# A two-layer decoder trunk with an expert mixer: token tile 0 ahead of tile 1, its key scores one group ahead, and the first expert group ahead of tile 1's last attention units and output projection

## The chip, the cores and the metric

One core of a Trainium2 chip runs the whole program. The metric is the device time of one execution in microseconds (us). TensorE does the matrix products, ScalarE the activation functions and many copies out of PSUM, VectorE the elementwise work and the top-k searches, GpSimd (POOL) issues the gathers, and SyncE (SP) issues the plain loads.

## The reference

Two layers act on x of 256 tokens by 1024 features. Each has two sub-layers, and each sub-layer normalises x (RMS) and applies a shift, a scale and a gate that come from a conditioning vector c through `ada_w` (1024 x 6144).

```
h   = rmsnorm(x, norm1_g) * (1 + scale1) + shift1
p   = h @ w_in                      # 1024 x 2584: convolution, RWKV-7 and attention inputs
mix = [conv(p), rwkv7(p), nsa(p)]   # 256 + 256 + 512 features, 8 attention heads
x   = x + gate1 * (mix @ w_out)
h   = rmsnorm(x, norm2_g) * (1 + scale2) + shift2
q   = h @ wq                        # 8 heads of 256, each half scored against 128 keys
s1, s2 = q[:, :128] @ k1.T, q[:, 128:] @ k2.T
e   = the 16 best of the 16 x 16 sums of the two top-16 lists   # of 16384 experts
gw  = softmax(of their scores)
hid = u[e] . h ;  act = gelu(hid) * gw
x   = x + gate2 * sum_k act_k * v[e_k]
```

So each token of each layer reads 8 x 16 = 128 rows of the table u and 128 rows of v, 4 KB each, at places that are known only once its scores are. A last RMS norm follows layer 2.

## The kernel before

The 256 tokens are T = 2 tiles of P = 128. A layer is one block in which each engine has its own program, and the engines meet through semaphores. An engine takes its instructions in the order written, so one that waits holds back all that stand behind it on that engine.

**Opening.** SP streams 512-column chunks of `ada_w` (2.1 MB each) into a ring of two slots (`wring`). For each of the first four chunks VectorE folds five of the eight 128-row blocks with the conditioning vector into one (`reduce_chunk`, L840 to L851), TensorE multiplies the other three and adds the fold and the bias (`modulation`, L1286 to L1305). The result is a row repeated on all partitions, so each modulated tile costs VectorE two passes of 1024 columns (`normed`, L827). Then come the transposes, and the first product with `w_in` (L1323).

**Input projection.** `w_in` goes through the same ring. VectorE meanwhile does the 31-tap convolution (L887) and the RWKV preparation. Six further `ada_w` chunks (`EARLY`) are loaded by SP into `scratch` and folded by VectorE; their modulations stand on TensorE at L1427 and in the schedule.

**Mixing.** The order of this stage is one list, `SCHEDULE` (L1811 to L1821), which TensorE, ScalarE and VectorE all walk: `level`/`join` (the triangular inverse of RWKV in six levels), `attend`/`turn` (16 attention units, k = 0 to 17 with a lag of two: units 0 to 7 are tile 0's heads, 8 to 15 tile 1's), `chunk`/`update` (the RWKV state in four chunks), the group norms, and the last two modulations. Up to two attention units stand beside each level and one beside each chunk.

**Output projection and queries.** L1657 to L1674 hold tile 0's two halves, then tile 1's, 64 products in all. VectorE adds them to x (L1154, L1155), norms, and TensorE transposes. Head 0's query products for tile 0 come first (L1734), its scores (L1738), and then VectorE's `choose(0, 0)` (L1170 to L1206), which finds the first 16 experts of each token.

**Experts.** A group is 8 of a token's 128 experts for one tile, so a layer has NG = 32 groups, 16 for each tile. For group g, POOL copies the indices (L513) and issues 8 gathers of u rows and 8 of v rows, 128 rows of 4 KB each (L507). `u_ring` and `v_ring` have 8 places each and lie in `scratch`, which the mixing stage uses before. POOL's order is u of group 0; then, in turn, u(1, k) and v(0, k); then u(2, k) and v(1, k); and so on. u(g + 1, k) waits until VectorE has used u(g, k). VectorE does one dot product per gathered row (L1223), ScalarE the gelu (L779) and a diagonal matrix of the weight (L785), and TensorE two 512-column products with each v row block (L1716). VectorE chooses head h + 1 of tile 0 and head h of tile 1 between the groups of head h, so that all 16 choices of a layer are done by group 15. The second half of the groups is a hardware loop.

```
for g in range(2):                      # L517, POOL
    fetch_indices(g, g)
    for k in range(GROUP):
        ...
        gather(u_rows, u_ring, u_landed, u_used, g, k, g * GROUP + k)
        if g:
            gather(v_rows, v_ring, v_landed, v_used, 0, k, k)
```

Of the kernel before, what the change touches and what calls it, by code (L numbers as in the profile page):

```python
# [5 lines left out]
ALU = mybir.AluOpType  # L6
# [7 lines left out]
P = 128  # L14
# [22 lines left out]
CHUNKS = ([("ada_w", i, 1) for i in (2, 3, 0, 1)]  # L37
          + [("w_in", i, 3 if i == 4 else 2) for i in W_IN_ORDER]
          + [("compression", 0, 1)]
          + [("ada_w", i, 1) for i in range(4, 12)]  # L40
# [6 lines left out]
EARLY = range(CH_MOD, CH_MOD + 6)  # L47
EARLY_PLACES = [*EARLY, CH_PEER]
RING_CHUNKS = [i for i in range(len(CHUNKS)) if i != SPARE and i not in EARLY_PLACES]
B_RWKV, B_Q, B_KV = B_CONV + 2, B_CONV + 6, B_CONV + 8  # L50
K_PE = 3
N_COPIED = B_CMP + 8


# [3 lines left out]


def chosen_at(t, h):  # L60

    if t == 0:
        return max(1, 2 * h)
    return min(2 * h + 3, 2 * PEER_HEADS)
# [20 lines left out]
def build_trunk(nc, a, out):  # L85
# [14 lines left out]
    with ExitStack() as ctx:  # L100
# [15 lines left out]
        mod = sb("mod", MODS)  # L116
        gain = sb("gain", D)
# [27 lines left out]
        cT = sb("cT", KC)  # L145
        stat = sb("stat", 96)
        layer_base = sb("layer_base", 1)
        idx_all = sb("idx_all", NG * GROUP, I32)
        idx_cur = sb("idx_cur", NIDX * GROUP, I32)
        wexp = sb("wexp", NG * GROUP)  # L150
        hid = sb("hid", 2 * GROUP)
        gel = sb("gel", 2 * GROUP)
        act_w = sb("act_w", 2 * GROUP)
# [3 lines left out]
        mod6 = cut(mod, 0, 6, D)  # L157
        ones = stat[:, 95:96]
        tok3 = cut(tok, 0, T, D)
        hT3 = cut(hT, 0, KC, SEQ)  # L160
        mix3 = cut(mixT, 0, KC, SEQ)
# [4 lines left out]
        wearly = [cut(scratch, 4104 + i * KC * 512, KC, 512) for i in range(2)]  # L166
        early_total = [cut(tok, i * 512, 512) for i in range(4)] + [cut(mixT, i * 512, 512) for i in range(2)]
        wspare = [cut(nsa, 1280, KC // 2, 512), cut(mixT, 0, KC // 2, 512)]
# [36 lines left out]
        zk = cut(mixT, 4 * SEQ, 3, P)  # L205
        zv = cut(mixT, 4 * SEQ + 3 * P, 3, P)
        prob = [cut(tok, i * 512, 512) for i in range(2)]
        probT = [cut(tok, 1024 + i * 512, 512) for i in range(2)]

        topv = cut(work, 0, T, 2, PEER_HEADS, TOPK)  # L210
        topi = cut(work, 512, T, 2, PEER_HEADS, TOPK).bitcast(U32)
        topf = cut(work, 1024, T, 2, PEER_HEADS, TOPK)
        best = cut(work, 1536, T, PEER_HEADS, TOPK)
        besti = cut(work, 1792, T, PEER_HEADS, TOPK).bitcast(U32)
        pos_f = cut(work, 2048, 2, TOPK)
        pos_i = cut(work, 2080, 2, TOPK).bitcast(I32)
        chosen = cut(work, 2112, 2, TOPK)
        left = cut(work, 3072, 2, P)
        left2 = work[:, 3584:3840]
# [1625 lines left out]
```

## Time and profile before

| what | value |
|---|---|
| device time, median of 3 runs (lowest to highest) | 2224.74 us (2221.69 to 2228.7) |
| the profiled execution: its own time, its span | 2232.37 us, 2230.6 us |
| TensorE busy, share of the span | 1727.7 us, 77% |
| VectorE, ScalarE, POOL busy | 1325.4 us, 445.0 us, 1171.4 us |
| moved by DMA | 646.66 MB, mean 290 GB/s |
| of it gathers (queue q0) | 536.94 MB, 65.1% of 16 engines' span |
| mean granted TensorE clock | 0.949 |

Busy shares are means over two layers, and each layer has a stage without DMA traffic and a stage filled with it; so the profile has to be read by stage. In what follows, a time with one or two decimals is a moment on the span's clock, and all moments are layer 0's where nothing else is said. A float32 product shows as two MATMUL records, so "x16" is 8 products.

### The profile page before, as it was taken

The numbers are of one execution on the slowest core, as the hardware profiler recorded it, in microseconds if no ns is written. First come the engines' busy times: TensorE is split into PE (matmuls) and PEld (weight loads), VectorE is DVE, ScalarE is ACT, GpSimd is POOL, SyncE is SP. The second block draws the span as 40 slices with busy tenths as digits, with TensorE's granted clock in tenths as the row PEclk, the third lists the DMA queues.
The fourth block names the chain that finished last, engine by engine and source line by source line (L and its number), as shares of the span: only waits on it lengthen the run. The fifth ranks groups of instructions, "written<-read, shape, count | busy, mean of one in ns | idle before, by whom it ended". The sixth has DMA issues, their size and how long they took to land. (4 is left out here: it accounts for less than half of the span.)

```text
span 2230.6 us, 20941 instructions
## 1 busy us (share of the span) xinstructions
PE 1727.7 (77%) x5841; PEld 917.8 (41%) x5841; DVE 1325.4 (59%) x3030; ACT 445.0 (20%) x1028; POOL 1171.4 (53%) x1196
## 2 busy tenths in 40 slices
PE   5999986788776677667779999868887666776776
PEld 3887654344322222222248876534433222222222
DVE  4945558788885444444359555577788754444443
ACT  1132231212122111111111332211222211111111
POOL 2000005777777777777520000067777777777774
PEclk9978998999999999999979799989999999999999
DMA  8650237999999999999887402479999999999997
GB/s 307 241 197 1 76 109 265 336 364 355 346 365 345 348 390 371 352 360 367 299 318 252 156 1 79 151 266 358 351 349 361 361 349 355 365 367 364 366 364 272
DMA packets 210027, 646.66 MB, mean 290 GB/s; under 512 B 19012, under 2 KB 30624, under 8 KB 209952
## 3 DMA queue, kind: packets, MB, share of 16 engines
q0 software_dynamic: 147456, 536.94, 65.1%
q1 hardware_dynamic: 62496, 108.78, 13.9%
q8 instruction: 40, 0.66, 0.1%
q14 instruction: 35, 0.29, 0.0%
HBM read 644.59 MB, written 1.05 MB: 289 GB/s over the span
## 5 line engine op out<-in xcount | busy, mean ns | idle before, releaser
L1716 PE MATMUL bank<-scratch,nsa 128*128 128x512 f32 x2048 | 1017.4, 627 | 409.9 <-DMA scratch<-in_peer_v_dram,idx_cur 349.9
L1223 DVE CUSTOM_DVE_ANT_0 scratch<-scratch,tok 128x1024 f32<-128x1024 f32 x512 | 616.4, 1224 | 501.1 <-DMA scratch<-in_peer_u_dram,idx_cur 497.3
L1716 PEld LDWEIGHTS bank<-scratch,nsa 128*128 128x128 f32 x2048 | 364.6, 195 | 1053.5 <-issue 506.6
L507 POOL DMA_INDIRECT scratch<-in_peer_v_dram,idx_cur x512 | 576.5, 1126 | 156.1 <-issue 135.1
L507 POOL DMA_INDIRECT scratch<-in_peer_u_dram,idx_cur x512 | 548.2, 1071 | 208.3 <-issue 116.0
L785 ACT ACTIVATE nsa<-ident,act_w 128x128 f32<-128x128 f32 x512 | 205.4, 401 | 1081.8 <-PE bank L1716 1054.5
L513 POOL COPY idx_cur<-idx_all 128x8 int32 (+1 forms) x64 | 20.3, 317 | 647.1 <-DVEq L1206 646.8
L1323 PE MATMUL bank<-hT,wring 128*128 128x256 f32 x640 | 144.1, 388 | 0.2 <-DMA wring<-in_w_in_dram 0.2
L1323 PEld LDWEIGHTS bank<-hT,wring 128*128 128x128 f32 x640 | 124.7, 195 | 18.9 <-issue 1.0
L1293 PE MATMUL bank<-wring,cT 128*128 128x512 f32 x72 | 40.5, 697 | 30.2 <-DMA wring<-in_ada_w_dram 30.2
L1665 PE MATMUL bank<-wring,mixT 128*128 128x512 f32 x128 | 56.3, 595 | 5.4 <-DVE mixT L1122 3.7
L1461 PE MATMUL bank<-scratch 128*128 128x128 f32 x448 | 57.3, 287 | 0.6 <-DVE scratch L1032 0.6
L1689 PE MATMUL bank<-hT,wring 128*128 128x256 f32 x256 | 56.6, 379 | 0.0
L1461 PEld LDWEIGHTS bank<-scratch 128*128 128x128 f32 x448 | 54.6, 201 | 2.4 <-issue 2.4
L1689 PEld LDWEIGHTS bank<-hT,wring 128*128 128x128 f32 x256 | 48.1, 191 | 6.2
L692 ACT ACTIVATE tok<-bank,stat 128x128 f32<-128x128 f32 (+1 forms) x64 | 26.4, 416 | 111.7 <-DVE stat L1082 111.7
L887 DVE SCALAR_TENSOR_TENSOR conv<-conv,cols_p 128x256 f32<-128x256 f32 x120 | 47.7, 478 | 0.0
L846 DVE SCALAR_TENSOR_TENSOR tok<-scratch,cT,tok 128x512 f32<-128x512 f32 x56 | 42.1, 752 | 2.0
L779 ACT ACTIVATE gel<-hid 128x8 f32<-128x8 f32 x64 | 13.4, 209 | 147.4 <-DVE hid L1223 147.3
L1223 DVE DVE_READ_ACCUMULATOR2_ANT hid<- 128x1 f32 x512 | 42.0, 82 | 0.0
L1570 PE MATMUL bank<-nsa 64*128 64x256 f32 (+1 forms) x128 | 39.9, 393 | 0.0
L1082 DVE TENSOR_REDUCE stat<-bank 128x2 f32<-128x256 f32 (+1 forms) x32 | 17.8, 557 | 36.7 <-PE bank L1572 36.4
(314 smaller groups left out, 1574.6 us busy)
## 6 DMA issues: line engine op xcount, KB each, us to landing
wring<-in_ada_w_dram SPq DMA_DIRECT2D x24, 1024.0 KB, 7.4
scratch<-in_ada_w_dram SPq DMA_DIRECT2D x24, 1024.0 KB, 10.6
wring<-in_w_in_dram SPq DMA_DIRECT2D x20, 1024.0 KB, 7.3
wring<-in_w_out_dram SPq DMA_DIRECT2D x8, 1024.0 KB, 6.2
wring<-in_peer_wq_dram SPq DMA_DIRECT2D x8, 1024.0 KB, 6.3
scratch<-in_peer_u_dram,idx_cur POOLq DMA_INDIRECT x512, 6.2
scratch<-in_peer_v_dram,idx_cur POOLq DMA_INDIRECT x512, 6.2
scratch<-in_peer_wq_dram SPq DMA_DIRECT2D x4, 1024.0 KB, 7.1
```

The lines of the kernel that those rows point to most:

```text
L507: pool.indirect_dma_start(ring[:, k, :], None, table, bass.IndirectOffsetOnAxis(ap=at, axis=0)).then_inc(landed[k], 16)
L785: act.activation(diag[k % 2], ident[:, :], ACT.Copy, scale=act_w[:, b * GROUP + k:b * GROUP + k + 1])\
L846: ins = stt(out=total, in0=weights(i, k), scalar=cT[:, k:k + 1], in1=total, op0=ALU.mult, op1=ALU.add)
L887: ins = stt(out=cval[:, i, :], in0=win, scalar=col(row), in1=cval[:, i, :], op0=ALU.mult, op1=ALU.add)
L1223: dve.tensor_tensor_reduce(out=row, in0=row, in1=tok3[:, t, :], scale=1.0, scalar=0.0, op0=ALU.mult, op1=ALU.add, accum_out=hid[:, b * GRO ...
L1293: ins = mm(to[:, :], cT[:, k:k + 1].to_broadcast([P, P]), weights(i, k), start=(k == 0), stop=False)
L1323: ins = mm(bank[n % 4][:, i * SEQ:(i + 1) * SEQ], weights(ch, k)[:, cols], hT3[:, k, :], start=(k == 0), stop=(k == KC - 1))
L1461: ins = mm(bank[b + j][:, (u % 4) * P:(u % 4 + 1) * P], lhs[:, u, :], rhs[:, u, :] if rhs is not None else ident[:, :], start=True, stop=True)
L1570: mm(bank[k % 2][:, b * n:(b + 1) * n], qT[rows, h // 2, t * P:(t + 1) * P], keys[rows, h // 4, 0:n], start=True, stop=False, skip_group_c ...
L1665: ins = mm(bank[n - B_OUT][:, :], mix3[:, k, t * P:(t + 1) * P], weights(CH_OUT + i, k), start=(k == 4), stop=(k == 3))
L1689: ins = mm(bank[2 + h % 2][:, j * SEQ + t0:j * SEQ + t1], weights(CH_PEER + h // 2, k)[:, c0:c0 + P], hT3[:, k, t0:t1], start=(k == 0), st ...
L1716: ins = mm(bank[2 * t + c][:, :], diag[k % 2], v_ring[:, k, c * 512:(c + 1) * 512], start=False, stop=False, skip_group_check=True)
```

## The change

The diff rewrites most of a layer's order. What it does:

- **One schedule for everything.** `SCHEDULE` now also holds the output projections, the norms, the queries, the scores, the choices and the 32 expert groups. All engines walk it, the hardware loops are gone.
- **Tile 0 first.** After attention unit 9's scores and the state chunks, tile 0's output projection, norm, query and first choice (`choose 0`) come ahead of attention units 10 to 17. Then follow attend 11, 12, 13, `choose 1`, `experts 0`, and only behind it turn 13, attend 14 to 17, tile 1's output projection and norm, then `experts 1`.
- **Scores one group ahead.** Only heads 0 and 1 of tile 0 are chosen ahead of group 1. Head h of tile 0 is chosen at group 2h - 3, head h of tile 1 at group 2h + 4 (the last one at 18), each scored just ahead of its group; queries are made for one tile at a time.
- **Modulation in columns.** Shift and scale are made as columns by one-column products and applied by ScalarE and VectorE when the transposed tile is copied out of PSUM, so the tile is only scaled by its root ahead of the transpose. For the expert rows, the modulated tile is transposed back (`back`).
- **Loads.** The eight later `ada_w` chunks and the first `peer_wq` chunk go through one new buffer `side`, loaded by POOL in halves (`load_side`); the first is issued at the start of the layer. VectorE folds all eight blocks of these. `w_out` can be loaded earlier. The second and third `peer_wq` chunks still take `w_out`'s slots, and the fourth still waits for the whole output projection.
- POOL starts gathering only when `y_psum` is 2 (the RWKV outputs of both tiles are done).

```diff
-CHUNKS = ([("ada_w", i, 1) for i in (2, 3, 0, 1)]
+CHUNKS = ([("ada_w", i, 1) for i in (2, 0, 3, 1)]
...
-EARLY = range(CH_MOD, CH_MOD + 6)
-EARLY_PLACES = [*EARLY, CH_PEER]
+SIDE_CHUNKS = [*range(CH_MOD, CH_MOD + 8), CH_PEER]
...
+                    def load_side(n):
+                        table, j, _ = CHUNKS[SIDE_CHUNKS[n]]
+                        for half in range(2):
+                            ks = slice(half * KC // 2, (half + 1) * KC // 2)
+                            if n:
+                                pool.wait_ge(side_used[half], n)
...
+                            pool.dma_start(side4[:, ks, :], of[:, ks, :]).then_inc(side_landed[half], 16)
+                    load_side(0)
...
+                    for n in range(1, len(SIDE_CHUNKS)):
+                        load_side(n)
...
+                    pool.wait_ge(y_psum, T)
                     for g in range(2):
                         fetch_indices(g, g)
                         for k in range(GROUP):
-                            if g == 0 and k == 4:
-                                pool.wait_ge(streamed, B_PEER + 2)
-                                pool.sem_inc(turns["pool"], 1)
                             gather(u_rows, u_ring, u_landed, u_used, g, k, g * GROUP + k)
...
+                    def column_products(to, w, c, start, stop):
+                        for q in range(4):
+                            ins = mm(to[:, q:q + 1], w[:, q * P:(q + 1) * P], c, start=start, stop=stop,
+                                     skip_group_check=True)
...
+                    pe.wait_ge(mod_copied, 4)
+                    modulation(CH_MOD + 5, bank[MOD_BANK[5]])
                     pe.wait_ge(cmp_hid, 2)
...
+                    reduce_chunk(CH_MOD + 5)
+                    mixed(0)
...
+                    def out_products(t, half):
+                        if half == 0:
+                            pe.wait_ge(o_copied, t + 1)
...
+                        else:
+                            pe.wait_ge(mix_ready, t + 2)
+                        for i in range(2):
...
+                            for k in ((4, 5, 6, 7), (0, 1, 2, 3))[half]:
+                                ins = mm(bank[OUT_BANK[t] + i][:, :], mix4[:, t, k, :], weights(CH_OUT + i, k),
+                                         start=(k == 4), stop=(k == 3), skip_group_check=True)
...
+                    def query(n):
+                        t, h = JOBS[n]
+                        i = CH_PEER + h // 2
...
+                        chunk_wait(pe, i)
+                        pe.wait_ge(hT_ready, 2 * T + 2 * t + 2)
...
+                    def experts(g):
+                        t = g // TG
...
+                        for k in range(GROUP):
+                            pe.wait_ge(diag_ready, GROUP * g + k + 1)
+                            pe.wait_ge(v_landed[k], 16 * (NG * l + g + 1))
+                            for c in range(2):
+                                ins = mm(bank[SUM_BANK[t] + c][:, :], diag[k % 2], v_ring[:, k, c * 512:(c + 1) * 512],
+                                         start=False, stop=False, skip_group_check=True)
+                            ins.then_inc(v_used, 1)
...
-SCHEDULE = turned(0)
-for _i in range(5):
-    SCHEDULE += [("level", _i)] + [("turn", 2 * _i)] * (_i > 0) + turned(2 * _i + 1)
-    SCHEDULE += [("join", _i), ("attend", 2 * _i + 2)]
...
+SCHEDULE = [("level", 0), ("cmp_max", 0), ("attend", 0), ("join", 0), ("level", 1), ("cmp_soft", 0), ("cmp_pT", 0),
+            ("turn", 0), ("attend", 1), ("join", 1), ("turn", 1), ("attend", 2),
...
+            ("level", 5), ("turn", 8), ("join", 5), ("reduce", 6), ("attend", 9), ("solve", 0), ("turn", 9),
+            ("chunk", 0), ("mod", 6), ("update", 0), ("affine", 0), ("chunk", 1), ("update", 1), ("y", 0),
+            ("mean", 0), ("chunk", 2), ("variance", 0), ("update", 2), ("keys", 0), ("scaled", 0),
+            ("chunk", 3), ("reduce", 7), ("update", 3), ("out_nsa", 0), ("y", 1), ("out", 0), ("add", 0),
+            ("norm", 0), ("mod", 7), ("mean", 1), ("variance", 1), ("attend", 10), ("columns", 0), ("query", 0),
+            ("scaled", 1), ("turn", 10), ("score", 0), ("back", 0), ("choose", 0), ("attend", 11), ("turn", 11),
+            ("query", 1), ("attend", 12), ("turn", 12), ("score", 1), ("attend", 13), ("weights", 0),
+            ("choose", 1), ("weights", 1), ("experts", 0), ("turn", 13), ("attend", 14), ("turn", 14),
+            ("attend", 15), ("turn", 15), ("attend", 16), ("turn", 16), ("attend", 17), ("out_nsa", 1), ("out", 1),
+            ("add", 1), ("norm", 1), ("columns", 1)]
...
+CHOSEN_AT = sorted([(2 * h - 3, 0, h) for h in range(2, PEER_HEADS)] + [(2 * h + 4, 1, h) for h in range(PEER_HEADS)])
...
+for _g in range(1, 32):
+    if _g == 1:
+        SCHEDULE += jobs_at("query", 1)
+    if _g > 0:
+        SCHEDULE += jobs_at("score", _g) + jobs_at("query", _g + 1)
+    SCHEDULE += [("experts", _g)]
...
+    SCHEDULE += jobs_at("weights", _g - 1) + jobs_at("choose", _g)
```

## Rows read from the trace of the kernel before

**Rows 1.** Windows of layer 1: us, busy per engine (PE, PEld, DVE, ACT, POOL), clock, DMA, GB/s.

```profile
1478.00:1861.00 383.00, 295.07 (x727) 129.54 (x725) 285.88 (x786) 79.50 (x173) 293.63 (x275) 0.97 0.96 352
1861.00:2204.00 343.00, 243.54 (x480) 84.97 (x480) 149.16 (x253) 51.32 (x135) 260.77 (x254) 0.97 0.98 364
```

**Rows 2.** Windows of layer 0 ahead of the steady gathers, same columns.

```profile
184.00:245.00 61.00, 60.22 (x414) 48.70 (x415) 36.15 (x85) 20.59 (x67) 0.00 (x0) 0.97 0.00 1
...
342.00:347.00 5.00, 5.00 (x25) 4.41 (x24) 3.54 (x12) 0.00 (x0) 0.19 (x1) 1.00 0.01 2
...
363.00:393.00 30.00, 15.65 (x29) 5.54 (x30) 25.96 (x69) 6.51 (x14) 24.15 (x19) 0.81 0.84 289
```

**Rows 3.** Timeline of POOL: start us, us, engine, line, operation [idle before <- releaser].

```profile
347.30 1.12 POOL L507 DMA_INDIRECT scratch<-in_peer_u_dram,idx_cur  x1 [1.06 <-issue]
...
362.96 1.16 POOL L507 DMA_INDIRECT scratch<-in_peer_u_dram,idx_cur  x1 [5.60 <-DVE hid L1223]
364.42 1.97 POOL L507 DMA_INDIRECT scratch<-in_peer_v_dram,idx_cur  x1 [0.30 <-issue]
...
387.15 0.94 POOL L507 DMA_INDIRECT scratch<-in_peer_v_dram,idx_cur  x1 [0.30 <-issue]
...
389.86 0.96 POOL L507 DMA_INDIRECT scratch<-in_peer_u_dram,idx_cur  x1 [0.97 <-POOL idx_cur L513]
...
1495.85 0.96 POOL L507 DMA_INDIRECT scratch<-in_peer_u_dram,idx_cur  x1 [0.97 <-POOL idx_cur L513]
```

**Rows 4.** Timeline of VectorE: choose(0, 0) from first to last, then groups 0 and 1.

```profile
336.27 0.29 DVE L1164 MAX8 work<-bank 128x8 f32<-128x128 f32 x1
...
345.58 0.23 DVE L1204 TENSOR_SCALAR idx_all<-work,layer_base 128x16 int32<-128x16 f32 x1
...
360.91 1.23 DVE L1223 CUSTOM_DVE_ANT_0 scratch<-scratch,tok 128x1024 f32<-128x1024 f32 x1 [0.20 <-DVE idx_all L1204]
...
380.23 1.22 DVE L1223 CUSTOM_DVE_ANT_0 scratch<-scratch,tok 128x1024 f32<-128x1024 f32 x1
```

**Rows 5.** Timeline of TensorE: group 0's products, first and last of eight.

```profile
371.21 3.61 PE L1716 MATMUL bank<-scratch,nsa 128*128 128x512 f32 x4 [13.68 <-ACT nsa L785]
...
392.69 1.96 PE L1716 MATMUL bank<-scratch,nsa 128*128 128x512 f32 x4 [1.75 <-DMA scratch<-in_peer_v_dram,idx_cur]
```

**Rows 6.** Timeline of TensorE: the last opening modulation, first product with w_in, two later modulations.

```profile
41.10 1.05 PE L1303 MATMUL bank<-brow,ident 128*128 128x128 f32 x8
...
49.48 12.82 PE L1323 MATMUL bank<-hT,wring 128*128 128x256 f32 x49
...
159.83 2.08 PE L1298 MATMUL bank<-tok,stat 128*128 128x512 f32 x2
161.70 1.63 PE L1303 MATMUL bank<-brow,ident 128*128 128x128 f32 x8
```

**Rows 7.** Timeline of TensorE: one tile-1 attention unit (scores, values, turn).

```profile
232.15 0.70 PE L1570 MATMUL bank<-nsa 64*128 64x256 f32 x2
...
234.08 1.09 PE L1589 MATMUL bank<-tok,nsa 128*64 128x128 f32 x8
...
236.99 0.60 PE L1603 MATMUL bank<-ident,tok 128*128 128x128 f32 x4
```

**Rows 8.** Timeline of VectorE: seven of eight blocks of one fold.

```profile
107.11 5.48 DVE L846 SCALAR_TENSOR_TENSOR tok<-scratch,cT,tok 128x512 f32<-128x512 f32 x7
```

**Rows 9.** Timeline of TensorE: output projection (40 and 16 records), query products.

```profile
303.17 17.43 PE L1665 MATMUL bank<-wring,mixT 128*128 128x512 f32 x40 [1.83 <-DVE mixT L1122]
...
328.40 3.73 PE L1689 MATMUL bank<-hT,scratch 128*128 128x128 f32 x32
```

**Rows 10.** Timeline of SP: the later peer_wq chunks, second and third, then the fourth's last half.

```profile
320.64 8.88 SPq L410 DMA_DIRECT2D wring<-in_peer_wq_dram  x4
...
330.11 0.94 SPq L410 DMA_DIRECT2D mixT<-in_peer_wq_dram  x1
```

**Rows 11.** Timeline of TensorE after a wait, and the window behind it.

```profile
274.90 0.34 PE L1544 MATMUL bank<-scratch 64*64 64x64 f32 x4 [2.55 <-DVE conv L1100]
...
276.00:278.00 2.00, 2.00 (x5) 0.63 (x4) 1.76 (x7) 0.00 (x0) 0.00 (x0) 0.50 0.00 0
```

More of the change, by code:

```diff
@@ new lines, in scaled_norm @@
+                    def scaled_norm(n):
+                        _, d, inv, _ = gn_views(n)
+                        g_row, b_row = (ROW_LNG, ROW_LNB) if n else (ROW_CGG, ROW_CGB)
+                        dve.wait_ge(gn_root, n + 1)
+                        s.then(tt(d, d, inv, ALU.mult))
+                        for j in range(2):
+                            ins = ts(d[:, j, :], d[:, j, :], col(g_row + j), col(b_row + j), ALU.mult, ALU.add)
+                            if n == 0 and j:
+                                ins.then_inc(gn_out, 1)
+                            else:
+                                s.did(ins)
@@ new lines, in _ @@
+                    s.wait()
+                    for i in range(2):
+                        s.did(ts(bias_c[:, 16 * i + 8:16 * i + 16], bias_c[:, 16 * i + 8:16 * i + 16], 1.0, None,
+                                 ALU.add))
+                    s.wait()
+                    dve.sem_inc(bias_ready, 1)
+                    for i in range(4):
+                        reduce_chunk(i)
+                        if i >= 2:
+                            dve.wait_ge(copied, 2 * (i - 1))
+                            shift_and_scale(0, slice(4 * (i - 2), 4 * (i - 1)))
+                            h1_columns(i - 2)
@@ L1159, in _, with add @@
-                    hT_copies(1, 1)
+                    def add(t):
+                        for i in range(2):
+                            cols = slice(i * 512, (i + 1) * 512)
+                            dve.wait_ge(streamed, B_OUT + 2 * t + i + 1)
+                            part = work[:, 1536 * i:1536 * i + 512]
+                            s.then(tt(part, bank[OUT_BANK[t] + i][:, :], gate2[:, 0, cols], ALU.mult))
+                            tt(x3[:, t, cols], x3[:, t, cols], part, ALU.add).then_inc(x_added, 1)
@@ L1295, in modulation @@
-                        if ks and K_PE - 1 not in ks:
+                            mm(to[:, 0:4], zero_b[:, :], zero_b[:, 0:4], start=True, stop=False, skip_group_check=True)
+                            for k in range(K_PE):
+                                column_products(to, weights(i, k), cT[:, k:k + 1], False, False)
+                        pe.wait_ge(w_reduced, nth_reduced(i))
+                        total = chunk_total(i)
+                        if j not in (4, 5, 10, 11):
+                            column_products(to, total, ones[:, :], i >= CH_IN, True)\
+                                .then_inc(streamed if i < CH_IN else mod_psum, 1)
@@ L1815 @@
[L1815 to L1821 removed]
+MOD_BANK = [7, 5, 5, 3, 2, 3, 6, 7]
@@ L1822 @@
+SCHEDULE += [("finish", 1)]
 N_PARAMS = 20
```

1081 lines of the change are left out of this document (561 added, 520 removed).

## The prediction, made before the change was run

> **What bounds the kernel now.** I read the windows by stage first, since a layer changes its bound twice. With both tiles' choices under way, and after them, the 16 DMA engines are busy 0.96 to 0.98 of the time at 352 to 364 GB/s [rows 1]: 32 groups of 8.4 MB (16 gathers of 128 rows of 4 KB) at that rate take about 23.5 us each. The mixing stage is the opposite: TensorE 60.2 of 61 us busy, DMA idle [rows 2]. Between the two lies a stretch that neither fills: 5 us with no DMA traffic just ahead of the first gather, then 30 us at 0.84 of the DMA and half of TensorE [rows 2].
>
> The timelines of POOL, VectorE and TensorE show why. The first u gather goes out at 347.3, as soon as the first choice is done at 345.8 [rows 3, 4]. VectorE then chooses again and starts group 0's dot products at 360.9. Only now does u(1, 0) go out (362.96, released by VectorE), and v(0, 0) stands behind it in POOL's order (364.42). The last v of group 0 goes out at 387.15 and TensorE is through with group 0 at 392.69 + 1.96 = 394.65 [rows 3, 5]. From 389.86 on, when u(2, 0) goes out, DMA sets the pace. **So the question of this change is when u(2, 0) goes out.** What is behind it, 30 groups of u and 31 of v, is the same in both kernels. In the new order u(2, 0) needs u(1, 0) used, and `experts 1` stands behind all of tile 1's work.
>
> **The path of the new kernel, step by step (layer 0).**
>
> *Start to level 5: nothing gained, within 12 us either way.* For: the last step between the folded chunk and the first `w_in` product took from 41.1 to 49.5 [rows 6]; with columns and tiles already transposed I work out 3 to 4 us instead of 8.4. A row modulation costs 2.08 + 1.63 us while the clock is low [rows 6], and four of the eight later ones become a few one-column products. Fewer attention units stand beside the levels, but those beside a level set its pace (a tile-1 unit is 234.08 + 1.09 - 232.15 = 3.0 us and a turn of 0.5 [rows 7]), so the levels take less by about two units. Against: VectorE now folds all eight blocks of each later chunk, about 0.5 + 5.5 us a chunk (seven blocks take 5.48 [rows 8]), between steps that TensorE waits for. The sixth stands behind the eight masks of the pair products, and TensorE's next step is its modulation: about 6 us of TensorE wait, with the compression scores behind it. The compression softmax moves into levels 0 and 1 (2 to 3 us), one or two group-norm steps move into the projection, and the modulations 0 and 1 of `side` too. My sums for the two sides come to about 20 us each. The first `side` load, 2.1 MB at 352 GB/s = 6 us, is issued beside the first two chunks at the layer's start, where the row of before has nothing like it: 0 to 6 us, and I take 3, in the sum above.
>
> The Trainium skill (DMA: Bandwidth & Descriptors, "Issuing engines are not separate DMA queues") says that loads issued by different engines share the same DMA engines; by it that load costs the full 6 us and POOL as issuer hides none of it.
>
> *Level 5 to the first gather.* Level 5 starts at 235.1. Its products, join, attend 9 and the solve: to 248. The fold beside them (6 us) ends at 247, and turn 9 waits for it: 249. Four state chunks with tile 0's norm: 19 us, 268. Tile 0's output projection, 16 products: 32 records at 17.43/40 = 0.436 us [rows 9] = 13.9 us, 282. Add, square, root, scale: 4 us during which TensorE waits, 286. Transposes, modulation 7, tile 1's norm: 5.5 us. Attend 10: 3. ScalarE's exponentials stand ahead of its half of the columns, so the query starts at 299.5: 32 records at 3.73 us warm [rows 9], 5.5 after a 5 us wait. VectorE's scaling of tile 1's norm ends at 309.3, then `choose 0`: 345.58 + 0.23 - 336.27 = 9.5 us [rows 4]. **First gather: 320 instead of 347.3.**
>
> *To group 0.* Attends 11, 12, 13 with TensorE cold after waiting for the choice, query 1: 14 us; `choose 1` and two normalisations: 11. **VectorE starts group 0 at 345 instead of 360.9.** All its u rows have long landed.
>
> *Group 0 on TensorE.* v(0, k) still stands behind u(1, k), which still waits for VectorE. So the stretch from VectorE's start to TensorE's last product is as before: 394.65 - 360.91 = 33.7 us [rows 4, 5], to 378.7. In program order turn 13, attends 14 to 17 and the output projection stand behind it and do nothing in that time. This is the step that the rest hangs on.
>
> *Tile 1's rest.* Turn and four attends, the last two without scores: 13.3 us. Output projection 13.9. Add, square, root (with a table load), scale: 5. Transposes and columns: 3. Sum 35.2. **VectorE starts group 1 at 414, and u(2, 0) goes out 1.3 us later, at 415.3, where before it was 389.9** [rows 3]: +25.4 us. Layer 1 repeats it: there u(2, 0) went out at 1495.85 [rows 3].
>
> *What comes with it.* The three later `peer_wq` chunks (6.3 MB, 17.9 us at 352 GB/s) were asked for at 320.6 to 331 [rows 10], when DMA had time before the gathers. Now they follow tile 1's output projection, from 403 on, and end at about 421: 5.7 us of them lie in the stage that DMA bounds. In that stage each query stands between two groups on TensorE, ScalarE's copy of it ahead of the gelu, and `choose` behind the gelu. From a group's last v row on, the products, scores, query, copy and gelu take about 7 us, `choose` and a normalisation 10, the first dot product 1.2: I get the next u place free after some 18.4 us, and POOL asks for it after about 18 of the 23.5: 1 us over the layer, bounded by 0 and 10. The loops' end and unrolling: 0, since no engine but DMA has less than a fifth of its time free there [rows 1].
>
> Sum: (25.4 + 5.7 + 1) = 32.1 us a layer, 64.2 for two. The profiled execution took 2232.4 us, so it would become 2296.6; it lies 7.6 above the median of the runs, so against the median, 2224.7 + 64 = **2289 us**.
>
> **A rule on the clock.** Behind a wait of 2.55 us TensorE ran at 0.50 of its clock, that is 1.2 GHz, for the windows that follow [rows 11]. The new path has about seven such waits in a layer (the sixth fold, turn 9, add and norm, the columns, `choose 0`, group 0, tile 1's norm). I counted 1.5 to 3 us for those where products follow at once, some 8 in the steps above. The Trainium skill (TensorE: Matmul & The Clock Gate, "Why this matters for your kernels") says that idle gaps between bursts of products put the clock back to its low level; by it all seven would cost, some 7 us more a layer, and the time would be 2303.
>
> **Rivals.**
> 1. *Faster: the front is much shorter than I say (0.17).* Place: the start up to level 5, and the state chunks. If every VectorE fold hides and all that is taken off TensorE counts (5 us at the start, 14 of modulations, two units beside the levels at 3.5, some 6 of waits in the state chunks), u(2, 0) goes out 32 us earlier than in my sum, at 383. Break-even is 389.9 - 5.7 - 1 = 383. The rival needs some 8 us more, the first `side` load for nothing (3) and a warm clock behind the waits (5): 375, a gain of 8 us a layer, 2209. For it: DMA does move 1.5 groups ahead of u(2, 0) in otherwise dead time. Against: so it did before, and the levels leave TensorE 0.8 of 61 us idle [rows 2], so there is little to win but work left out.
> 2. *No change (0.05):* the 32 us come off, the 8 do not: 2218 to 2231.
> 3. *Slower still: the expert stage loses its DMA share (0.14).* Choices now come up to 6 us later in a group; if the u place is late by 1 us in each of 13 groups, and the first choice is late too (no head start for u(0), so the 345 becomes 350), it is 32 + 13 + 5 = 50 us a layer at most, 45 likely: 2315.
> 4. *My forecast (0.64):* 2262 to 2318.
>
> **Numbers.** The likeliest case gives 2289. The range takes in its unknowns (12 us a layer at the front, 10 in the stage) and the nearer ends of rivals 2 and 3: 2220 to 2322. A measurement of this kernel can tell about 0.3%, 7 us, from no change. Slower 0.64 + 0.14 = 0.78, within 0.3% 0.05, faster 0.17.
>
> **What would show it.** First gather of layer 0 near 320, VectorE's first dot product near 345, TensorE's last product of group 0 near 379 with turn 13 right behind it, u(2, 0) near 415; DMA at 0.8 from there to 379 and then near 0 until 403; from then on 0.96 and more. It is wrong if tile 1's attention units run while group 0's v rows land, if u(2, 0) goes out before 390, or if level 5 starts before 220.

## The result, and the profile after

The changed kernel takes **2374.5 us** (median of 4 runs, 2364.0 to 2378.9) against 2226.7 us for the kernel before (4 runs): a ratio of 1.0643, 95% interval 1.0576 to 1.0709. The forecast was 2289 us with a range of 2220 to 2322. The sign was right; the size was not: 148 us more, where 64 were forecast. The profiled execution (its span 2372.9 us against 2230.6) puts the time in these stretches. The moments are POOL's first u gather of a group, and its first memory set of layer 1 (1115.33 and 1179.93).

| stretch | before | after | more | forecast |
|---|---|---|---|---|
| layer 0: start to u(2, 0) | 389.9 | 432.7 | 42.8 | 25.4 |
| u(2, 0) to u(16, 0) | 333.8 | 347.9 | 14.1 | 6.7 up to the layer's end |
| u(16, 0) to u(31, 0) | 344.4 | 350.4 | 6.0 | |
| u(31, 0) to layer 1 | 47.3 | 49.0 | 1.7 | |
| layer 1: start to u(2, 0) | 380.5 | 423.6 | 43.0 | 25.4 |
| u(2, 0) to u(16, 0) | 332.2 | 349.8 | 17.5 | 6.7 up to the end |
| u(16, 0) to u(31, 0) | 346.4 | 360.8 | 14.4 | |
| u(31, 0) to the end | 56.1 | 58.9 | 2.8 | |

So two things were mis-sized: the front by 17 us a layer, and the expert stage by 15 and 28.

The timeline of TensorE in the changed kernel, at the two waits of the front and around group 0 (columns as in [rows 5]):

```profile
184.95 1.84 PE L1383 MATMUL bank<-stat,side_total 128*128 128x1 f32 x8 [7.00 <-DVE side_total L907]
...
195.69 3.78 PE L1580 MATMUL bank<-ident,scratch 128*128 128x128 f32 x16
...
262.15 3.67 PE L1622 MATMUL bank<-scratch 128*128 128x64 f32 x16 [5.36 <-ACT scratch L755]
...
393.65 1.95 PE L1804 MATMUL bank<-scratch,nsa 128*128 128x512 f32 x4 [0.53 <-DMA scratch<-in_peer_v_dram,nsa]
395.44 0.60 PE L1718 MATMUL bank<-ident,tok 128*128 128x128 f32 x4
```

TensorE waits 7.00 us for VectorE's sixth fold. Level 0 starts at 195.69, 11.5 us later than before; level 5 is late by the same 11.4. The second wait is 5.36 us, named after ScalarE. Turn 13 (395.44) stands right behind group 0's last product, as forecast.

VectorE at the seventh fold, the first dot products of groups 0 and 1, and group 9's weights:

```profile
252.43 5.58 DVE L907 SCALAR_TENSOR_TENSOR side_total<-side,stat,side_total 128x512 f32<-128x512 f32 x7
258.16 0.17 DVE L1196 RECIPROCAL stat<-stat 128x2 f32<-128x2 f32 x1
...
362.88 1.22 DVE L1286 CUSTOM_DVE_ANT_0 scratch<-scratch,tok 128x1024 f32<-128x1024 f32 x1
...
430.67 1.21 DVE L1286 CUSTOM_DVE_ANT_0 scratch<-scratch,tok 128x1024 f32<-128x1024 f32 x1
...
642.98 0.17 DVE L1294 TENSOR_TENSOR nsa<-nsa,wexp 128x8 f32<-128x8 f32 x1 [6.38 <-ACT nsa L782]
```

The fold stands ahead of the normalisation of attend 8 (258.16), and the row maxima of attend 9's scores follow that. ScalarE's exponentials of attend 9 wait for those maxima, and the copies of `solve` stand behind them on ScalarE; this is the 5.36 us above. Further down, VectorE idles 6.38 us for a gelu. ScalarE shows why:

```profile
640.93 0.38 ACT L770 ACTIVATE side_total<-bank 128x256 f32<-128x256 f32 x1 [7.21 <-PE bank L1775]
...
642.62 0.21 ACT L782 ACTIVATE nsa<-nsa 128x8 f32<-128x8 f32 x1
```

The copy of a query (L770) waits for TensorE, whose query stands behind the products of the group before. The gelu is next in ScalarE's order, and the choice follows the gelu on VectorE.

POOL, at the first gather, at group 1's first u with the v and u behind it, at u(2, 0), and in a later group:

```profile
339.60 1.02 POOL L508 DMA_INDIRECT scratch<-in_peer_u_dram,nsa  x1 [1.00 <-POOL nsa L514]
...
364.92 1.16 POOL L508 DMA_INDIRECT scratch<-in_peer_u_dram,nsa  x1 [15.37 <-DVE nsa L1286]
366.39 1.97 POOL L508 DMA_INDIRECT scratch<-in_peer_v_dram,nsa  x1 [0.30 <-issue]
368.66 1.98 POOL L508 DMA_INDIRECT scratch<-in_peer_u_dram,nsa  x1 [0.30 <-issue]
...
373.24 0.94 POOL L508 DMA_INDIRECT scratch<-in_peer_u_dram,nsa  x1 [0.30 <-issue]
...
432.70 1.16 POOL L508 DMA_INDIRECT scratch<-in_peer_u_dram,nsa  x1 [44.65 <-DVE nsa L1286]
...
655.75 1.16 POOL L508 DMA_INDIRECT scratch<-in_peer_u_dram,nsa  x1 [3.10 <-DVE nsa L1286]
```

The first gather comes at 339.6, 20 us behind the forecast; from there all goes as forecast (93.1 us to u(2, 0), forecast 95.3). At 655.75 POOL stands 3.10 us for a place that a late choice keeps. And some gathers take 0.94 us, others 1.97: that became the subject of the experiments. The windows of the two stages in both layers (columns as in [rows 1]):

```profile
433.00:780.00 347.00, 268.07 (x864) 132.00 (x864) 252.10 (x702) 85.11 (x175) 262.44 (x238) 0.96 0.94 342
780.00:1131.00 351.00, 245.94 (x554) 92.94 (x552) 170.93 (x338) 58.64 (x145) 267.25 (x256) 0.98 0.97 358
1603.00:1953.00 350.00, 268.59 (x867) 133.54 (x866) 252.89 (x702) 83.51 (x173) 262.16 (x238) 0.95 0.94 340
1953.00:2314.00 361.00, 248.37 (x556) 93.26 (x555) 171.29 (x338) 60.23 (x146) 277.53 (x255) 0.98 0.95 347
```

342 and 340 GB/s where [rows 1] had 352, and 358 and 347 where it had 364. No other engine has become full; POOL's busy time is three quarters of each window, before and after.

### The profile page after: what moved, and what is told of

Read it like the earlier page. It is cut to its first block and busy times, and to the rows that moved or that the text cites. A ratio compares the mean times of both kernels' runs of the same rounds, so it can differ in the third digit from the quotient of the medians.

```text
span 2372.9 us, 21597 instructions
## 1 busy us (share of the span) xinstructions
PE 1751.8 (74%) x6365; PEld 994.0 (42%) x6365; DVE 1338.9 (56%) x3144; ACT 492.7 (21%) x1118; POOL 1232.5 (52%) x1232
## 3 DMA queue, kind: packets, MB, share of 16 engines
HBM read 642.51 MB, written 1.05 MB: 271 GB/s over the span
## 5 line engine op out<-in xcount | busy, mean ns | idle before, releaser
L508 POOL DMA_INDIRECT scratch<-in_peer_u_dram,nsa x512 | 572.6, 1118 | 332.3 <-DVE nsa L1286 144.2
L508 POOL DMA_INDIRECT scratch<-in_peer_v_dram,nsa x512 | 582.6, 1138 | 156.1 <-issue 145.5
L788 ACT ACTIVATE nsa<-ident,nsa 128x128 f32<-128x128 f32 x512 | 202.1, 401 | 905.8 <-PE bank L1804 883.7
L457 POOL DMA_DIRECT2D side<-in_ada_w_dram x32 | 24.4, 762 | 446.7 <-DVEq L912 411.6
L1429 PE MATMUL bank<-hT,wring 128*128 128x256 f32 x640 | 144.1, 387 | 0.0
L1294 DVE TENSOR_TENSOR nsa<-nsa,wexp 128x8 f32<-128x8 f32 x64 | 10.7, 167 | 182.9 <-ACT nsa L782 182.9
L907 DVE SCALAR_TENSOR_TENSOR side_total<-side,stat,side_total 128x512 f32<-128x512 f32 x112 | 84.2, 752 | 5.8
L514 POOL COPY nsa<-idx_all 128x8 int32 (+1 forms) x64 | 21.2, 331 | 90.9 <-issue 90.7
L1775 PE MATMUL bank<-hT,wring 128*128 128x128 f32 x512 | 65.1, 290 | 0.0
L770 ACT ACTIVATE side_total<-bank 128x256 f32<-128x256 f32 x32 | 12.3, 383 | 219.9 <-PE bank L1775 219.9
L1383 PE MATMUL bank<-stat,wring 128*128 128x1 f32 x192 | 43.1, 353 | 6.3 <-DVE wring L907 6.3
L1383 PEld LDWEIGHTS bank<-stat,wring 128*128 128x128 f32 x192 | 42.2, 330 | 7.0 <-DVE wring L907 7.0
```

Of the source, the lines that this page charges most:

```text
L457: pool.dma_start(side4[:, ks, :], of[:, ks, :]).then_inc(side_landed[half], 16)
L508: pool.indirect_dma_start(ring[:, k, :], None, table, bass.IndirectOffsetOnAxis(ap=at, axis=0)).then_inc(landed[k], 16)
L788: act.activation(diag[k % 2], ident[:, :], ACT.Copy, scale=act_w[:, b * GROUP + k:b * GROUP + k + 1])\
L907: ins = stt(out=total, in0=weights(i, k), scalar=cT[:, k:k + 1], in1=total, op0=ALU.mult, op1=ALU.add)
L1383: ins = mm(to[:, q:q + 1], w[:, q * P:(q + 1) * P], c, start=start, stop=stop, skip_group_check=True)
L1429: ins = mm(by_tile(bank[n % 4], i), weights(ch, k)[:, cols], hT4[:, :, k, :], start=(k == 0), stop=(k == KC - 1))
```

## Experiments

Times are medians; a ratio is to the kernel before on the same chip, the changed kernel's being 1.0643. A difference of ratios of 0.01 is 22 us, and each ratio is known to some 0.7%.

### What sets the pace of a group

Three edits of the kernel before. The first two also leave out the addition of the experts' sum to x, so they do not compute the reference's result. Half of each v row:

```diff
-    v_rows = a["peer_v"].rearrange("l e d -> (l e) d")
+    v_rows = a["peer_v"].rearrange("l e (h d) -> (l e h) d", h=2)
...
-                        pool.indirect_dma_start(ring[:, k, :], None, table,
+                        to = ring[:, k, 0:D // 2] if table is v_rows else ring[:, k, :]
+                        pool.indirect_dma_start(to, None, table,
...
-                                ins = mm(bank[2 * t + c][:, :], diag[k % 2], v_ring[:, k, c * 512:(c + 1) * 512],
+                                ins = mm(bank[2 * t + c][:, :], diag[k % 2], v_ring[:, k, 0:512],
```

> The kernel before, with half of each v row gathered (2 KB instead of 4 KB, 6.3 MB a group instead of 8.4); each product reads the half row twice, and the experts' sum is not added to x. Theory D (bytes set the pace of the groups): a group falls from 23.4 us to POOL's own floor of about 21.6 (16 gathers of 0.94 + 0.30 us, 1.2 us for the index copy, the rest idle), 62 groups give 2225 - 110 = 2115 us. Theory P (POOL's issuing sets it, and its long gathers come from VectorE): the period stays at 23.4 and the time at 2220 to 2230, with the DMA share down by a quarter.

A short dot product:

```diff
-                            row = u_ring[:, k, :]
+                            row = u_ring[:, k, 0:P]
-                            dve.tensor_tensor_reduce(out=row, in0=row, in1=tok3[:, t, :], scale=1.0, scalar=0.0,
+                            dve.tensor_tensor_reduce(out=row, in0=row, in1=tok3[:, t, 0:P], scale=1.0, scalar=0.0,
```

> The kernel before, with VectorE's dot product over 128 of 1024 features, and the experts' sum not added to x. Theory P: no gather lies beside a long dot product any more, all take 0.94 us instead of up to 1.99, a group takes 21.6 to 22 us, 2110 to 2140 us in all, and the transfers reach some 385 GB/s. Theory D: the gathers stay long or POOL waits for places, a group stays at 23 to 23.4 us, 2200 to 2225 us.

The index copy ahead (in the loop over groups; the same in the two groups ahead of it):

```diff
-                            gate(pool, "pool", v_used, GROUP * (g - NIDX + 1) + RING)
-                            fetch_indices(b, g)
+                            gate(pool, "pool", idx_ready, g + 1)
                             for k in range(GROUP):
                                 gather(u_rows, u_ring, u_landed, u_used, b, k, GROUP * g + k)
+                                if k == GROUP - 1 and not (last and m == NIDX - 1):
+                                    gate(pool, "pool", v_used, GROUP * (g - NIDX + 2) + RING)
+                                    copy_indices((b + 1) % NIDX, g + 1)
                                 gather(v_rows, v_ring, v_landed, v_used, (b + NIDX - 1) % NIDX, k,
```

> The kernel before, with POOL's copy of the next group's indices moved ahead of the group's last v gather, so that the wait of 0.97 us for the copy lies under that gather. Theory P: 0.97 us less in each of 62 groups, 60 us less: 2165 us. Theory D: POOL's saved time becomes waiting, 2225 us, no change.

| run | us | ratio (95%) | group in 2 to 15, 16 to 30 of layer 0 |
|---|---|---|---|
| before | 2226.7 | 1 | 23.8, 23.0 |
| half v rows | 2280.9 | 1.021 (1.014 to 1.027) | 24.6, 24.4 |
| short dot product | 2073.8 | 0.928 (0.922 to 0.934) | 21.0, 20.9 |
| index copy ahead | 2159.4 | 0.966 (0.960 to 0.972) | 23.5, 21.2 |

The windows, of the half rows first, then of the short dot product, then of the index copy ahead:

```profile
733.00:1098.00 365.00, 242.98 (x484) 84.64 (x483) 154.10 (x262) 51.30 (x135) 281.73 (x256) 0.97 0.81 259
```

```profile
386.00:681.00 295.00, 248.23 (x656) 114.58 (x654) 152.34 (x714) 69.20 (x152) 217.00 (x239) 1.00 1.01 399
```

```profile
718.00:1036.00 318.00, 234.82 (x478) 81.54 (x479) 152.67 (x260) 53.18 (x137) 246.92 (x256) 0.99 1.01 394
```

With a quarter of the bytes gone the group is not shorter but longer, with DMA at 0.81. With the dot product short, the same bytes move at 399 GB/s. So 352 GB/s was never the limit of the transfers: **theory D is out.** Theory P's numbers missed too: it put the half rows at 2220 to 2230 us (2281 measured) and the short dot product at 2110 to 2140 (2074). Whether the transfers could go beyond 400 GB/s is open. The groups of POOL's instructions (L507, u then v; mean ns of one behind the busy time) in the stretch from u(2, 0) to u(31, 0) of layer 0, before and with the short dot product:

```profile
L507 POOL DMA_INDIRECT scratch<-in_peer_u_dram,idx_cur x232 | 251.2, 1083 | 90.1 <-issue 51.8 <-POOL idx_cur L513 24.3 <-PE bank L1716 13.9
```

```profile
L507 POOL DMA_INDIRECT scratch<-in_peer_u_dram,idx_cur x233 | 221.8, 952 | 91.2 <-issue 60.7 <-POOL idx_cur L513 23.5 <-PE bank L1716 6.7
```

Its idle time is the same in both: 0.3 us ahead of each gather, 1 us a group for the index copy. The gathers alone went from 1083 to 952 ns (v: 1110 to 952). 16 x (0.95 + 0.30) + 1.0 = 21.0 us is the measured group. **POOL's issuing sets the pace, and a gather beside a full dot product takes up to 1.99 us instead of 0.94.** The trace of the kernel before shows the same without any edit: of its 1024 gathers, 314 overlap no dot product, and they take 0.95 us on average (9 of them over 1.2); the 49 that touch three dot products in a row all take over 1.9, 1.98 on average.

The Trainium skill (SBUF — State Buffer, "Who interferes with whom") says that a VectorE instruction with two inputs in SBUF contends with a GpSimd instruction that reads SBUF, and that the shared ports are an exclusive lock. This trace agrees in size: a dot product reads row and token from SBUF and takes 1.22 us, and the longest gathers lose 1.05. That the gather waits for these ports is not shown by a run.

In the kernel with the index copy ahead the wait of 0.97 us for it has become 0.16:

```profile
890.89 0.20 POOL L513 COPY idx_cur<-idx_all 128x8 int32 x1
891.25 0.96 POOL L507 DMA_INDIRECT scratch<-in_peer_v_dram,idx_cur  x1 [0.16 <-POOL idx_cur L513]
```

In the second half of layer 0 each group gained 1.8 us, more than the 1.0 taken away, as fewer gathers were held up (15 of 240 over 1.2 us, before 44); in the half with choices only 0.4. The half v rows made the u gathers longer (1202 ns). All but one of that kernel's 266 gathers over 1.2 us lie beside a dot product; why more of them fall so was not settled.

### The front: two folds

```diff
-            ("level", 5), ("turn", 8), ("join", 5), ("reduce", 6), ("attend", 9), ("solve", 0), ("turn", 9),
+            ("level", 5), ("turn", 8), ("join", 5), ("attend", 9), ("reduce", 6), ("solve", 0), ("turn", 9),
...
-                    reduce_chunk(CH_MOD + 5)
                     mixed(0)
...
+                    reduce_chunk(CH_MOD + 5)
                     dve.wait_ge(cmp_sig, 1)
```

> The changed kernel, with VectorE's sixth fold put where VectorE waits for ScalarE's sigmoid (ahead of the masks), and the seventh behind attend 9's normalisation instead of ahead of it. Theory (TensorE's waits of 7.0 us at 184.95 and 5.4 us at 262.15 are these two folds): first gather at 327 to 329 instead of 339.6, 24 us less in two layers, 2350. Rival (the folds fill time in which VectorE's next step is needed anyway): less than 4 us a layer, 2366 or more.

Ratio 1.0533 (1.046 to 1.0605), 2341.5 us: 24 us less by the ratios. The first gather of this kernel:

```profile
322.70 1.02 POOL L508 DMA_INDIRECT scratch<-in_peer_u_dram,nsa  x1 [1.00 <-POOL nsa L514]
```

16.9 us earlier than 339.60, and 3 from the forecast's 320, where the two waits were 12.4 us. The rest is about what the clock gives back: from the sixth fold's modulation to level 0 TensorE took 10.7 us in the changed kernel and 7.4 here, and the first products of `solve` took 3.67 and 2.00. Behind the wait for that fold the changed kernel ran at half of full speed, 1.2 GHz:

```profile
186.00:196.00 10.00, 9.51 (x59) 8.90 (x60) 2.20 (x3) 1.82 (x4) 0.00 (x0) 0.50 0.43 143
```

### Group 0 ahead of tile 1's rest

Three edits of the changed kernel: group 0's diagonals (ScalarE) and products (TensorE) taken out of their place and put behind tile 1's norm, its dot products left where they are; group 0's v rows gathered ahead of group 1's u rows; all of group 0 but its u gathers behind tile 1.

```diff
+                        if g:
+                            diagonals(g)
...
                         elif part == "columns":
                             h_columns(i, 0)
+                            if i == 1:
+                                diagonals(0)
...
                             transposes_h(1, i)
+                        elif part == "columns":
+                            if i == 1:
+                                experts(0)
...
-                            experts(i)
+                            if i:
+                                experts(i)
```

```diff
                             gather(u_rows, u_ring, u_landed, u_used, g, k, g * GROUP + k)
-                            if g:
-                                gather(v_rows, v_ring, v_landed, v_used, 0, k, k)
+                        if g == 0:
+                            for k in range(GROUP):
+                                gather(v_rows, v_ring, v_landed, v_used, 0, k, k)
```

```diff
-            ("choose", 1), ("weights", 1), ("experts", 0), ("turn", 13),
+            ("choose", 1), ("weights", 1), ("turn", 13),
...
-            ("add", 1), ("norm", 1), ("columns", 1)]
+            ("add", 1), ("norm", 1), ("columns", 1), ("experts", 0)]
```

> The changed kernel, with group 0's diagonals and v products behind tile 1's output projection and norm; VectorE's dot products of group 0 stay where they are. Theory (group 0's v rows hold tile 1's rest back by 22 us a layer, 395.4 against 373): u(2, 0) goes out at about 411 instead of 432.7 in layer 0, and 2374 becomes 2330. Rival (tile 1's rest takes longer without the pause, or the later v products of group 0 now hold u(2, k) or group 1 back by as much): u(2, 0) earlier by less than 10 us, 2355 or more.

> The changed kernel, with POOL gathering all eight v rows of group 0 ahead of group 1's u rows, so that they no longer wait for VectorE's use of group 0. Theory (group 0's products wait for v(0, k) because it stands behind u(1, k)): the v rows go out from 349 on, TensorE is through with group 0 at about 388 instead of 395.6, u(2, 0) goes out at about 425 instead of 432.7, and 2374 becomes 2355 to 2360. Rival (TensorE's products of group 0 are paced by the diagonals or by the products themselves): less than 3 us a layer.

> The changed kernel, with group 0 on all three engines behind tile 1's attention units, output projection, norm and columns, so that only its eight u gathers stand ahead of them. Theory (group 0 ahead holds tile 1's rest back by 22 us, but u(1, k) then waits for group 0's dot products instead): VectorE starts group 0 at about 399, POOL then needs some 25 us for u(1, k) and v(0, k), u(2, 0) goes out at 420 to 426 instead of 432.7, 2355 to 2362. Rival (all that is won comes back in the second wait): u(2, 0) at 430 or later, 2370 or more.

| run | us | ratio (95%) | u(0, 0) to u(2, 0), layer 0 |
|---|---|---|---|
| the changed kernel | 2374.5 | 1.064 (1.058 to 1.071) | 339.6 to 432.7: 93.1 |
| late sums | 2345.0 | 1.051 (1.045 to 1.057) | 338.8 to 416.0: 77.2 |
| v rows first | 2356.4 | 1.053 (1.046 to 1.059) | 338.1 to 425.1: 87.0 |
| group 0 back | 2357.1 | 1.058 (1.053 to 1.064) | 337.5 to 430.3: 92.8 |

TensorE with the late sums, where it takes up tile 1's rest, and the window behind that:

```profile
372.10 0.68 PE L1706 MATMUL bank<-nsa 32*64 32x128 f32 x2 [18.17 <-ACT hT L751]
...
372.00:390.00 18.00, 16.13 (x58) 10.75 (x58) 3.93 (x13) 5.52 (x14) 11.60 (x14) 0.50 0.97 360
```

POOL with group 0 back:

```profile
404.08 1.16 POOL L508 DMA_INDIRECT scratch<-in_peer_u_dram,nsa  x1 [56.59 <-DVE nsa L1286]
405.55 1.97 POOL L508 DMA_INDIRECT scratch<-in_peer_v_dram,nsa  x1 [0.30 <-issue]
...
430.31 1.38 POOL L508 DMA_INDIRECT scratch<-in_peer_u_dram,nsa  x1 [0.97 <-POOL nsa L514]
```

The late sums take 15.9 us off, not 22. TensorE goes on with tile 1 at 372.1 instead of 395.4, but behind a wait of 18.17 us its clock stays at 0.50 until 390, and from there to u(2, 0) it takes 43.9 us instead of 37.3. That wait is not won back: ScalarE's gelu of group 0 still stands ahead of its copy for the attention unit. In the changed kernel TensorE stood 20.06 us for group 0's first diagonal instead. The v rows ahead take 6.1 off. Moving the whole group back takes 0.3 off: VectorE then reaches group 0 at 402, and the 16 gathers of u(1, k) and v(0, k) follow in POOL's 26 us. For u(2, 0) the rival of that run holds, what is won comes back. So **putting the whole group ahead costs u(2, 0) nothing against putting it behind; 16 us are lost because its products, and their waits for v rows, stand ahead of tile 1's rest on TensorE.** The time of the kernel with group 0 back fell to 2357 all the same, 0.6% by the ratios. In its profile layer 1's groups are shorter (24.0 us against 24.5), which no step of mine explains, and the interval reaches almost to no change.

### The half with choices

The gelu ahead of the query copy, on ScalarE of the changed kernel:

```diff
                                        ACT.Gelu).then_inc(gel_ready, 1)
+                        while held:
+                            query_copy(held.pop(0))
...
                         elif part == "query":
-                            query_copy(i)
+                            if i > 3:
+                                held.append(i)
+                            else:
+                                query_copy(i)
```

> The changed kernel, with ScalarE's copy of a query moved behind the gelu of the group that it shares a step with (from the fifth query on). Theory (the copy waits for TensorE's products of the group before, the gelu and VectorE's choice stand behind it, and the choice then delays the dot products and the u places): the choice starts some 6 us earlier, POOL's waits for VectorE, 9.6 and 15.3 us in the two layers, are gone, and 2374 becomes 2345 to 2355. Rival (the loss in the expert stage comes from long gathers alone): those waits go, the gathers take their time, 2368 to 2374.

> The changed kernel, with VectorE's dot product over 128 of 1024 features, and the experts' sum not added to x. Theory (the changed kernel's longer groups are gathers held up beside dot products in close order): groups of 21.0 us from group 2 to 31, as in the kernel before with the same edit, and some 2170 us. Rival (they are waits for queries and choices): groups of 21.7 us or more, POOL waiting for VectorE in them, 2210 or more.

> The changed kernel with both the gelu ahead of the query copy and the dot product over 128 of 1024 features (the experts' sum not added to x). Theory (what is left of 22.4 us a group in the half with choices is the choice that comes late behind the query copy): 21.0 to 21.3 us a group in both halves, POOL's waits for VectorE under 10 us a layer, 2207 - 30 = 2177. Rival (the choices are too many or badly spaced for the half): 21.8 us or more and 2190 or more.

| run | us | ratio (95%) | group in 2 to 15, 16 to 30 of layer 0 |
|---|---|---|---|
| the changed kernel | 2374.5 | 1.064 (1.058 to 1.071) | 24.8, 23.4 |
| gelu first | 2346.7 | 1.054 (1.046 to 1.061) | 24.3, 23.7 |
| short dot product | 2208.0 | 0.987 (0.979 to 0.995) | 22.4, 21.0 |
| both | 2167.1 | 0.973 (0.966 to 0.979) | 21.1, 20.9 |

POOL's waits with the short dot product, then with both (total us, times, longest; one of 44 us in each is u(2, 0)'s own):

```profile
POOL scratch L508 <- DVE nsa L1286: 78.7, 29, 43.8
```

```profile
POOL scratch L508 <- DVE nsa L1292: 55.1, 24, 45.3
```

The gelu ahead of the copy ends POOL's waits for VectorE behind u(2, 0): 9.6 and 15.3 us in layers 0 and 1 of the changed kernel, 0 and 0.3 here. With short dot products the second half takes 20.9 to 21.0 us in both kernels, so nothing but gathers held up made it slower in the changed one. The half with choices stays at 22.4: 35 us of waiting for VectorE. The gelu ahead of the copy brings it to 21.1, the value of the kernel before. So both causes are there: late choices, and held-up gathers. They are coupled. Counted in the timelines of layer 0: in the changed kernel 0.80 of the dot products of groups 2 to 15 start within 1.25 us of the one before (before: 0.52; gelu first: 0.64), probably because a late choice lets rows pile up, and 0.17 of the gathers take over 1.9 us (before: 0.10; gelu first: 0.14).

Groups 20 to 31 as a hardware loop again:

> The changed kernel, with its groups 20 to 31 as a hardware loop on TensorE, ScalarE and VectorE as in the kernel before. Theory (the code written out slows the second half's groups, 23.4 and 23.9 us against 23.0): those twelve groups take 23.0 us again, 15 us less in two layers, 2359. Rival (the difference is how the gathers fall beside the dot products, not the code): 2370 to 2378, and 23.3 or more.

2368.1 us, ratio 1.0584 (1.0511 to 1.0656). The groups 19 to 30 took 22.8 and 23.7 us (changed kernel: 23.4 and 23.9). The interval holds both expectations; this stays open.

### Together, and two faster kernels

> The changed kernel with three edits together: the late sums of group 0, the gelu ahead of the query copy, and the two moved folds. If their causes are separate the gains add: 29 measured for the first, 20 to 30 and 24 expected for the others, 2374 - 78 = 2296. If they share a wait: 2310 to 2330.

2300.9 us, ratio 1.032 (1.025 to 1.039), 71 us less by the ratios. The three alone gave 30, 24 and 24 by the ratios, 78 in all, so within the noise the gains add.

> The same three edits and the index copy ahead of the last v gather. Theory P (POOL's issuing sets the pace of the groups in this kernel too): 0.97 us in each of 62 groups and what the earlier gathers bring, as in the kernel before (72 us measured): 60 to 70 us below the kernel with three edits, about 2235. If other waits of POOL take its place: 20 to 40 us.

2236.2 us (10 runs), ratio 1.0035 (1.0007 to 1.0062): another 64 us less by the ratios, and still 0.35% above the kernel before, with an interval that just excludes 1. So the order of the change, mended, is no gain by itself: the index copy brings as much in the kernel before. There, with group 0's v rows ahead of group 1's u rows as well:

> The kernel before, with the index copy ahead of the last v gather and all v rows of group 0 ahead of group 1's u rows. Theory P (POOL's order is what sets the pace, and it stands idle for 5 us ahead of u(1, 0)): eight gathers leave the stretch 363 to 388, u(2, 0) goes out at 381 instead of 389, 15 us less than with the index copy alone: 2145. Rival (u(1, k) now goes out 4 us later and group 1's dot products with it): 2155 to 2165.

2147.5 us, ratio 0.962 (0.953 to 0.971). Both once more, beside each other:

> The kernel before with the index copy ahead of the last v gather, run again beside the next one on the same chip: 2155 to 2165, as before.

> The kernel before with the index copy ahead and group 0's v rows ahead of group 1's u rows, again. Theory (u(2, 0) goes out 6 to 9 us earlier in each layer): 12 us below the kernel beside it. Rival (what the start of the stage gains, the groups lose to gathers held up): less than 5 us.

2149.5 us, ratio 0.965 (0.961 to 0.970), and 2144.9 us, 0.965 (0.960 to 0.969). u(2, 0) comes 35.5 us behind u(0, 0) instead of 41.1, as the theory says, but 4.6 us between the medians, where 12 were expected, is too little to tell the two apart, and the rival (less than 5) stands. **Both are 3.5% faster than the kernel before, and some 9% faster than the changed kernel.**

## Why the prediction was right in sign and wrong in size

- *"From 389.86 on, when u(2, 0) goes out, DMA sets the pace."* **Wrong, and the root of the larger miss.** [rows 1] show 0.96 to 0.98 of DMA and 352 to 364 GB/s; I took a high share for a limit. [rows 3] had the contrary: POOL with 0.30 us between gathers, no wait for a place once u(1, 0) is out, and gathers of 1.97 beside others of 0.94.
- *"I get the next u place free after some 18.4 us ... 1 us over the layer, bounded by 0 and 10."* The chain (query, copy, gelu, choice) was the right one; the price was 20.1 and 31.9 us over groups 2 to 30. I counted only POOL's waits, and put them at 1 us: they were 9.6 and 15.3 us in layers 0 and 1. The other part is gathers held up beside dot products: the 464 gathers of the stage took 1.12 and 1.14 us on average instead of 1.10, which is 11 and 21 us. (The two parts overlap a little, as a wait for VectorE takes the place of that for the index copy.) Long gathers stood in the trace of before, and I did not read them.
- *"The fold beside them (6 us) ends at 247, and turn 9 waits for it: 249."* **Failed**: the fold stood ahead of attend 8's normalisation and attend 9's row maxima, ScalarE's exponentials waited for those, and its copies for `solve` stood behind them. Turn 9 came at 265.6.
- *"Start to level 5: nothing gained, within 12 us."* Level 5 came 11.4 us late, at the bound. The wait of "about 6 us" for the sixth fold was 7.00, and I had set it off against gains in the levels; the five levels took 50.8 us, as before (50.9). The clock was then at 0.50 for 10 us; the Trainium skill's rule (TensorE: Matmul & The Clock Gate, "Why this matters for your kernels"), that idle gaps put the clock back, is what the trace shows behind this wait. The two folds together are the front's 17 us: with both moved, the first gather came at 322.7.
- *Group 0 on TensorE, 33.7 us, and tile 1's rest, 35.2 us.* **Right**: 362.88 to 395.60, 32.7, and 395.44 to 430.67, 35.2. Of this block the late sums win 16 us, and the early v rows 6.
- *5.7 us for the later query chunks.* No run shows this term. It was worked out from 352 GB/s as a limit, and the stage has none there: 399 GB/s with the short dot product.
- None of the three signs that were to show the forecast wrong came about: each asked for a faster kernel, and the miss lay on the other side. Rival 3 (the u place late in each group, 0.14, 2315) was the mechanism nearest to what happened, and too cheap for the same reason. What the first `side` load cost, and with it the rule on shared DMA engines, no run here shows.

The sum as it should have read, per layer: 43 to u(2, 0) instead of 25.4, 20 to 32 in the groups instead of 6.7, 2 to 3 at the end: 142 us in the profiled execution.

## What to carry to other kernels

A DMA share of 0.97 is no proof of a limit: look whether the engine that issues the transfers ever waits for a place, and halve the bytes in one run to see. Where one queue issues all gathers, the time of each issue, each copy in between, and what another engine does to the issue while it runs, are the price of the stage. A step put on an engine that runs ahead (a fold, a query copy) is not free if the next step of that engine feeds a third one; follow the order behind it to its end.

## What the runs showed of the hardware that I had not expected

- A gather of 128 rows of 4 KB costs POOL 0.94 us plus 0.30 to the next, and up to 1.99 beside back-to-back dot products; beside short ones all but 5 of the 464 from u(2, 0) to u(31, 0) stayed under 1.2.
- One core's gathers reached 399 to 402 GB/s. The Trainium skill (DMA: Bandwidth & Descriptors, "Where 436 GB/s comes from") has the HBM side bind at about 358 GB/s for a core; with this core alone at work the measurement says otherwise.
- 2 KB v rows instead of 4 KB took POOL nearly as long to issue (mean 1089 ns, before 1110, from u(2, 0) to u(31, 0) of layer 0), and the kernel became 2% slower.
